# The fourth tile of the first norm, transposed by DMA instead of TensorE

## The diff under test

The fourth tile (`tt == 3`) is transposed by four DMA transposes from the SyncE queue, each from 128 tokens x 1,024 channels in `xn3` into a quarter of a new buffer `xt3` in SBUF. Eight VectorE operations then read `xt3` and write `h`. The new buffer lies in the first tile's part of `xres`, which is not used at that time. Each of the four transposes is declared to write the whole of `xt3`, and all use one semaphore. The other three tiles are transposed as before.

```diff
+    XT3 = buf("xt3", A_X + 4096, 4096, BF16)
...
         def turned(tt):
+            if tt == 3:
+
+                x3 = XT3.t[:].rearrange("p (k t) -> p k t", k=8)
+                for i in range(4):
+                    P.op("sp", lambda e, i=i: e.dma_start_transpose(out=x3[:, :, i * 128:(i + 1) * 128], in_=XN3[i * 1024, (i + 1) * 1024]),
+                         reads=[XN3.iv(i * 1024, (i + 1) * 1024)], writes=[XT3.iv()], dma="d_xt3", cost=0.1, nbytes=262144)
+                for k in range(8):
+                    P.op("dve", lambda e, k=k: e.tensor_scalar(out=hk(k, 128 + 512 * tt, 512), in0=XT3[k * 512, (k + 1) * 512], scalar1=A1[k, k + 1],
+                                                               scalar2=MODC[k, k + 1], op0=ALU.mult, op1=ALU.add),
+                         reads=[XT3.iv(k * 512, (k + 1) * 512), A1.iv(), MODC.iv(0, 8)],
+                         writes=[H.iv(k * NTH + 128 + 512 * tt, k * NTH + 640 + 512 * tt)], cost=0.3)
+                return
             turn(XN if tt == 2 else XN3, 4, 128 + 512 * tt, None, ("dve", "act") if tt == 2 else ("dve",))
```

## The program it belongs to

```python
h = rms_norm(x, g_mix[l]) * (1 + sc1) + sh1
z = h @ w_in[l] + b_in[l]                                  # (B, T, IN_WIDTH)
q, k, v, conv_b, conv_c, conv_x, gate_a, gate_c = jnp.split(z, splits, axis=-1)
attn = sliding_window_sink_attention(q, k, v, sinks[l])    # (B, T, D)
conv = conv_b * causal_depthwise_conv(conv_c * conv_x, conv_w[l])   # (B, T, D)
merged = jax.nn.sigmoid(gate_a) * attn + jax.nn.sigmoid(gate_c) * conv
x = x + ga1 * (merged @ w_out[l])
...
# then a second norm, a SwiGLU feed-forward part of width 2816, and a final norm
```

## The kernel as it stood

| what | value |
|---|---|
| median of three runs | 1039.27 us |
| profiled execution, its own time | 1038.8 us |
| its span on the slowest core (core 4) | 1037.1 us |
| spans of the eight cores | 1030.9 to 1037.1 us |
| TensorE matmul busy | 969.0 us (93%) |
| VectorE busy | 578.2 us (56%) |
| ScalarE busy | 387.7 us (37%) |
| mean granted TensorE clock, core 4 | 0.990 of full speed |

### Its profile

One profiled execution on the slowest core, in us unless ns is written; L12 is line 12 of the kernel. 1 busy time (PEld: TensorE's weight loads), 2 busy tenths in 40 slices (PEclk: granted clock), 3 DMA queues, 4 the chain that ended last, 5 costly groups with the idle time before them and its releaser, 6 DMA issues.

```text
span 1037.1 us, 15487 instructions; the slowest of 8 cores (1030.9 to 1037.1 us)
## 1 busy us (share of the span) xinstructions
PE 969.0 (93%) x5578; PEld 451.0 (43%) x5578; DVE 578.2 (56%) x823; ACT 387.7 (37%) x596; POOL 208.1 (20%) x282
## 2 busy tenths in 40 slices
PE   0599999999999999999989999999999999999993
PEld 0454444444444444444434444444444444444443
DVE  0447868685869786868876512244212243253656
ACT  3466545454545454545357611100111100234233
POOL 3000213132121211113554210000100001113213
PEclk9999999999999999999989999999999999999997
DMA  9970563665362533123702352200522203020222
GB/s 205 192 206 1 82 103 40 105 104 82 53 130 86 122 115 48 22 41 51 123 10 32 51 82 41 40 1 1 92 41 41 41 1 57 15 82 1 82 82 82
DMA packets 44650, 72.25 MB, mean 70 GB/s; under 512 B 19600, under 2 KB 21904, under 8 KB 42528
## 3 DMA queue, kind: packets, MB, share of 16 engines
q0 software_dynamic: 21600, 45.36, 27.7%
q1 hardware_dynamic: 22976, 25.91, 8.0%
HBM read 108.15 MB, written 8.45 MB: 112 GB/s over the span
## 4 chain that ended last, share of the span: by engine, by line
PE 80%; DVE 8%; DMA 4%; issue 3%; ACT 3%; POOL 1%; DVEq 0%; ACTq 0%; POOLq 0%
PE psum L967 29%; PE psum L586 27%; PE psum L980 14%; PE psum L909 5%; DMA wadaB<-w_ada_l 4%; DVE rden L763 3%; PE psum L738 3%; PE psum L714 1%; DVE cv L661 1%; DVE nrm L764 1%; DVE pT L726 1%; PE psum L469 1%; DVE cv L669 1%; DVE nrm L766 0%; DVE u L649 0%
## 5 line engine op out<-in xcount | busy, mean ns | idle before, releaser
L586 PE MATMUL psum<-h,ws 128*128 128x512 bf16 (+1 forms) x1744 | 370.0, 364 | 5.1 <-ACT kT L597 1.4
L967 PE MATMUL psum<-h,fws 128*128 128x512 bf16 x1408 | 307.1, 380 | 0.0
L586 PEld LDWEIGHTS psum<-h,ws 128*128 128x128 bf16 x1744 | 160.1, 98 | 182.0 <-issue 29.5
L967 PEld LDWEIGHTS psum<-h,fws 128*128 128x128 bf16 x1408 | 138.1, 98 | 169.1 <-issue 5.1
L975 DVE TENSOR_TENSOR mg<-psum,sg 128x512 bf16<-128x512 f32 x88 | 60.7, 690 | 198.6 <-PE psum L967 193.7
L972 ACT ACTIVATE sg<-psum 128x512 bf16<-128x512 f32 x88 | 52.4, 596 | 308.6 <-PE psum L967 300.0
L980 PE MATMUL psum<-mg,fwo 128*128 128x512 bf16 (+1 forms) x760 | 153.1, 363 | 1.0 <-DVE mg L975 1.0
L763 DVE RECIPROCAL rden<-rden 128x256 f32<-128x256 f32 x64 | 111.9, 1749 | 12.0 <-ACT rden L761 11.3
L987 DVE SCALAR_TENSOR_TENSOR xres<-psum,modc,xres 128x512 f32<-128x512 f32 (+1 forms) x104 | 73.8, 710 | 78.2 <-PE psum L980 78.2
L777 POOL TENSOR_TENSOR mg<-nrm,cv 128x256 bf16<-128x256 f32 x64 | 53.7, 840 | 296.6 <-DVE nrm L766 154.1
L980 PEld LDWEIGHTS psum<-mg,fwo 128*128 128x128 bf16 x760 | 74.3, 98 | 79.2 <-issue 1.5
(11 more groups left out here) (92 smaller groups left out, 708.1 us busy)
## 6 DMA issues: line engine op xcount, KB each, us to landing
ws<-w_in_l POOLq DMA_DIRECT2D x50, 256.0 KB, 5.3
fws<-w_fi_l POOLq DMA_DIRECT2D x44, 256.0 KB, 4.7
wadaB<-w_ada_l POOLq DMA_DIRECT2D x20, 512.0 KB, 6.8
xres<-xtok SPq DMA_DIRECT2D x8, 1024.0 KB, 10.3
xres<-xt SPq DMA_DIRECT2D x8, 1024.0 KB, 6.4
out<-xres SPq DMA_DIRECT2D x12, 512.0 KB, 2.7
fwo<-w_fo_l POOLq DMA_DIRECT2D x22, 256.0 KB, 6.4
wadaA<-w_ada_l POOLq DMA_DIRECT2D x4, 512.0 KB, 23.5
```

What stands on the lines that cost most here:

```text
L586: P.op("pe", [lambda e, k=k: e.matmul(bank(b)[:, 0:n], lhsT=WS[s * 1024 + k * 128, s * 1024 + (k + 1) * 128], rhs=hk(k, col, n), start=(k ...
L967: P.op("pe", [lambda e, k=k, w=w, wo=wo, b=b: e.matmul(bank(b), lhsT=w[wo + k * 128, wo + (k + 1) * 128], rhs=hk(k, 128 + tt * 512, 512), ...
```

## Forecast, written ahead of the run

The prediction took TensorE to set the pace between 84 and 104 us: about 6 us of waiting, 1.5 filled and 2.0 saved, about 2.7 us longer. It forecast 1042 us, between 1036.8 and 1054.

## Measured

The edit hardly moved the run time (+0.21%).

The changed kernel takes 1040.3 us in the median of 20 runs, the kernel before 1038.84 us beside it; the ratio is 1.0021 (95% interval 1.0014 to 1.0028), or about 2.2 us slower. The two medians are only 1.5 us apart because the ratio leaves out three executions at a lower clock and because the others of the kernel before fall into two groups, near 1037 and 1039 us, between which its median lies. A second series on another chip gave 1039.52 against 1037.37 us, a ratio of 1.0019 (1.0009 to 1.0028).

What follows compares the result with a forecast made beforehand.

Steps and rivals of the forecast that it cites:

- TensorE sets the pace there, and its 1.96 us of transposes are on the path: Between 84 and 104 us TensorE is almost without a gap; removing the fourth tile's 32 transposes saves 1.96 us.
- The eight VectorE operations become somewhat cheaper: The fourth tile's eight scale-and-shift operations, 3.71 us from PSUM, become somewhat cheaper, at most 0.46 us each.
- The four transposes wait for each other, 4 us each, 16 us in all: Each declared to write the whole new buffer, the fourth tile's DMA transposes run in series, estimated 4 us each (2.7 to 5.3).
- TensorE waits 6 us, and attention steps fill 1.5 of it: Before the fourth tile's key matmuls, near 98.3 us, TensorE waits about 6 us; only attention steps, perhaps 1.5 us, move forward.
- Some of the wait may come back, by VectorE catching up: VectorE, catching up during TensorE's wait for the fourth tile, may give some of it back; no size given.
- the forecast of 2.7 us more: Net effect around the fourth tile: TensorE waits about 6 us, fills 1.5 and saves 2.0, so about 2.7 us longer.
- its end of the chain, 101.3 us: The first quarter of the normalised tile is ready at 85.05 us; four transposes in series end near 101.3 us.
- within 0.2%: Case that the whole kernel's time stays within 0.2% of the kernel before; chance 0.3.
- slower: Case that the whole kernel becomes slower by over 0.2%; chance 0.55.

## Review

### Why the prediction was right, and where its steps were off

The main cause of the measured outcome: the four DMA transposes run one behind the other, so that the fourth tile is ready about 13.8 us after the first is issued, plus 2.7 us of scaling on VectorE; around this the build-time scheduler made another order, in which TensorE waits 1.52 us for ScalarE and 0.7 to 1.5 us for the tile. This idle time uses up the 1.96 us of transposes that were saved, and 8 of 16 cores run the matmuls after it at the lower clock. Four runs show it. With the four transposes in flight together and the order made anew, the kernel took 1036.97 us, a ratio of 0.9997 to the kernel before: the loss is gone. With them together in the changed kernel's order it took 1039.52 us, as long as the change on the same chip: the order is enough for nearly all of the loss (1.5 of 2.0 us in the mean core, up to the output projection). With nine useless matmuls in TensorE's wait, and the tile no earlier, it took 1037.67 us, 1.85 us less than the change, with the clock behind the wait at 1.00 on every core: most of what the slowest core lost goes with the clock, while the mean core stays 1.0 us behind the kernel before. And with plain copies chained in the order of the kernel before, the tile left untransposed, it took 1042.55 us: without the new order such a chain costs more.

Point by point:

- *TensorE sets the pace there, and its 1.96 us of transposes are on the path.* Right in the kernel before. But with them taken away and tile 3 in time (transposes together, order made anew), only 1.1 us came back at the key tile, since VectorE, waiting in order for the DMA, then held up a mask that TensorE needs.
- *The eight VectorE operations become somewhat cheaper.* Right: 2.67 against 3.71 us.
- *The four transposes wait for each other, 4 us each, 16 us in all.* The mechanism was right; the first three follow one another at 3.2 us, the last takes 4.1 us to land, and it is 13.8 us in all.
- *TensorE waits 6 us, and attention steps fill 1.5 of it.* Mis-sized, and the step that failed most, in the main because the chain (13.8 instead of 16 us) and the scaling behind it (2.7 instead of 3.2 us) ended earlier. Two score steps came forward, worth 0.64 us (0.32 us each, 97.34 to 97.66 us), but the second of them had to wait 1.52 us itself, because ScalarE, busy with a gate of 0.69 us, had yet to empty the PSUM banks that successive score steps share. What is drawn forward to fill a wait has waits of its own. The idle time in the rows is 1.52 + 0.94 = 2.46 us on the slowest core.
- *What was left out: the clock.* On the slowest core the 16 matmuls after the wait took 5.30 instead of 3.61 us. The sum had no term for it.
- *Some of the wait may come back, by VectorE catching up.* Some did: 0.4 us, in the mean of the cores, between this stage and the output projection. That VectorE gave it back is not shown; the two score steps drawn forward, 0.64 us, no longer stand there.

On core 0, whose clock did not fall, the rows add up: -1.96 us of transposes, +0.64 us of score steps, +1.52 and +0.73 us of waits give +0.93; the measured shift of the key tile is 16.67 - 15.40 = 1.27 us, and the remaining 0.34 us, short gaps between rows, are not explained one by one. On the slowest core the fall of the clock adds 1.69 us, and it stands at 18.54 us. Against the forecast of 2.7 us more (its end of the chain, 101.3 us, is 0.25 us above its own terms, 85.05 and 16 us), 2.2 us were measured, on the line between its two likelier cases, "within 0.2%" and "slower". That the two are so near is in part luck: the forecast had too long a wait, too large a filling, and no clock, and these errors in part cancel. With the clock held up by the useless matmuls the mean core lost 1.0 us, less than half of the forecast.

### What to carry to other kernels

To take work off a busy engine is worth no more than what the replacement's latency leaves of it: add up the chain from the first producer to the first reader, with every wait that a too wide declared write makes, before counting the saving. Where a scheduler fixes the order from estimated times, a new delay also reorders the work around it, and the new order can cost as much as the delay; test both apart, by keeping the order and removing the wait, and by making it anew. And an idle stretch of a few microseconds on TensorE can be paid twice, once as a wait and once as a lower clock behind it, on some cores and not on others; the slowest core counts.

### What the runs showed of the hardware

- A DMA transpose of 256 KB of bf16 within SBUF lands 3.1 us after issue and keeps SyncE's queue 1.24 us; a plain copy of the same bytes within SBUF lands in 2.3 us and keeps it 0.47 us. In a chain they follow at 3.2 and 2.4 us. The fourth of the chained transposes took 3.8 to 4.6 us on all 16 cores, and 3.1 to 3.3 us where the four went together; why is left open. The Trainium skill's page "Advanced Engine Details and Errata" (section "X-Bar Transpose (TRN2)") says that transpose DMAs are as fast as regular ones; at this size they are not, and the measurement decides.
- The granted clock fell on 8 of 16 cores of the changed kernel, where TensorE had been busy 2.0 to 2.6 of the 5 us before the 16 matmuls, and not on the other 8, where it had been busy 2.2 to 2.8; and on none of 8 where fillers made it 4.3 to 4.8. Cores with the same gaps differ; what decides among them is left open.
- Nine matmuls of 512 columns that do nothing took 1.85 us off the changed kernel's time.
